# A denoising trunk's prologue: first FFN inputs made per feature chunk on three engines, first products 384 columns wide

## The edit

- The transposed rows are copied from the banks to `hf` while the last `w_ada` slabs are still coming: half of each tile on ScalarE, half on VectorE.
- When the shift is there, two engines modulate the same `hf`, chunk by chunk, for all 384 tokens (two instructions a chunk, one per group): VectorE writes rounded `h_hi`, ScalarE writes fp32 `hm`. `h_lo` is `hm - h_hi`: chunks 0 to 3 on GpSimd, 4 to 7 on VectorE, the latter after the `w_lo` of blocks 0, 1 and 2.
- `w_hi` of blocks 0 and 1 moves from VectorE to ScalarE, that of block 2 from ScalarE to VectorE.
- TensorE's first two blocks are 48 products of 384 columns: 16 with `h_hi` and `w_hi` in step with the chunks, 16 with `w_lo`, 16 with `h_lo` chunk by chunk. Before it was 64 narrower ones and 16 of 384 columns.
- The 8 unread products (identity times ones) ahead of the first products become 2 before each of the last three slabs and 2 after the last turn.

```diff
-UNREAD = 8
+UNREAD = 2
+LATE = 2 * (NT - 1)
+    hm = place("hm", [P, DC, T], F32, span[0])
+    first_high_counts = (2, 3, 5, 6)
...
# TensorE, prologue
             def slab(n, half=half):
+                if half == 3 and n > 0:
+                    unread()
                 pe.wait_ge(ada_first_in[4 * half + n], 16)
                 return ada_first[4 * half + n]
             ada_half(half, 6, slab)
         pe.wait_ge(mods_made, 1)
         ada_turn(0, 7)
-        pe.wait_ge(consts_set, 1)
-        for _ in range(UNREAD):
-            mm(psum[6][:, 0:P], ident, ones[:, :], start=True, stop=True)
-        pe.wait_ge(mods_made, 2)
-        first_tile(0)
+        unread()
+        for c in range(DC):
+            pe.wait_ge(h_low_made if c < 4 else h_high_made, first_high_counts[c % 4])
+            for j in range(2):
+                if c == 0:
+                    pe.wait_ge(w_hi_made, j + 1)
+                    if j == 1:
+                        pe.wait_ge(mods_made, 2)
+                mm(psum[6 + j][:, 0:T], w_hi[:, j, c * P:(c + 1) * P], h_hi[:, c, :], start=(c == 0), stop=False)
+        for j in range(2):
+            pe.wait_ge(w_lo_made, j + 1)
+            for c in range(DC):
+                mm(psum[6 + j][:, 0:T], w_lo[:, j, c * P:(c + 1) * P], h_hi[:, c, :], start=False, stop=False)
+        for c in range(DC):
+            if c < LATE:
+                pe.wait_ge(h_lo_made, c + 1)
+            else:
+                pe.wait_ge(h_lo_last, (c - LATE) // 2 + 1)
+            for j in range(2):
+                last = mm(psum[6 + j][:, 0:T], w_hi[:, j, c * P:(c + 1) * P], h_lo[:, c, :], start=False,
+                          stop=(c == DC - 1))
...
# ScalarE, boundary(0)
+                for t in range(NT):
+                    act.wait_ge(hn_turned, 2 * t + 1)
+                    A(hf[:, t, 0:4, :].rearrange("p k n -> p (k n)"), psum[2 * t][:, :], ACT.Copy).then_inc(turn_copied_a, 1)
                 ada_copy(0, 6)
-                for t in range(NT - 1):
-                    modulate(e, t, 0)
-                    modulate(e, t, 1)
-                modulate(e, 2, 1)
-                modulate(e, 2, 0)
+                split(0)
+                split(1)
...
+                for c in range(DC):
+                    for g, ts in enumerate((slice(0, 1), slice(1, NT))):
+                        last = A(hm[:, c, P * ts.start:P * ts.stop].rearrange("p (t n) -> p t n", n=P), hf[:, ts, c, :],
+                                 ACT.Identity, bias=mod[:, c, g:g + 1], scale=s_cols[:, c, g:g + 1])
+                    last.then_inc(chunk_modulated, 1)
...
# VectorE, boundary(0)
-                round_first(0)
+                for t in range(NT):
+                    dve.wait_ge(hn_turned, 2 * t + 2)
+                    V.tensor_copy(hf[:, t, 4:8, :].rearrange("p k n -> p (k n)"), psum[2 * t + 1][:, :]
+                                  ).then_inc(turn_copied_v, 1)
+                ada_add(1, 6)
+                mod_add(0, 7)
...
+                for c in range(DC):
+                    for g, ts in enumerate((slice(0, 1), slice(1, NT))):
+                        last = V.tensor_scalar(h_hi[:, c, P * ts.start:P * ts.stop].rearrange("p (t n) -> p t n", n=P),
+                                               hf[:, ts, c, :], s_cols[:, c, g:g + 1], mod[:, c, g:g + 1],
+                                               ALU.mult, ALU.add)
+                    last.then_inc(h_low_made if c < 4 else h_high_made, 2 - c % 2)
                 split(0)
-                hi_of(e, 0, 0)
-                round_first(1)
-                hi_of(e, 0, 1)
                 split(1)
-                hi_of(e, 1, 0)
-                hi_last(e, 0)
-                hi_of(e, 1, 1)
-                hi_last(e, 1)
-                lo_last(e, 1)
-                lo_last(e, 0)
+                dve.wait_ge(w_hi_made, 2)
+                round_first(2)
+                split(2)
+                for c in range(LATE, DC):
+                    dve.wait_ge(chunk_modulated, c + 1)
...
+                    last = V.tensor_tensor(h_lo[:, c, :], hm[:, c, :], h_hi[:, c, :].bitcast(F32), ALU.subtract)
+                    if c % 2 == 1:
+                        last.then_inc(h_lo_last, 1)
...
# GpSimd, boundary(0)
-                for half in (1, 0):
-                    for t in range(NT - 1):
-                        lo_half(e, t, half)
+                for c in range(LATE):
+                    gp.wait_ge(chunk_modulated, c + 1)
...
+                    G.tensor_tensor(h_lo[:, c, :], hm[:, c, :], h_hi[:, c, :].bitcast(F32),
+                                    ALU.subtract).then_inc(h_lo_made, 1)
```

More of the change, by code:

```diff
@@ L338, in build @@
     h_low_made, h_high_made, h_lo_made = sem("h_low_made"), sem("h_high_made"), sem("h_lo_made")
-    consts_in, consts_set = sem("consts_in"), sem("consts_set")
+    consts_set = sem("consts_set")
     vec_in, x_in = sem("vec_in"), sem("x_in")
@@ L342, in build @@
     cond_made = sem("cond_made")
+    chunk_modulated = sem("chunk_modulated")
+    first_high_counts = (2, 3, 5, 6)
     out_stored = sem("out_stored")
@@ L1657, in _ @@
         first_slabs(range(3))
-        sp.dma_start(base_k[:, :], ins["k_base"]).then_inc(consts_in, 16)
+        sp.dma_start(base_k[:, :], ins["k_base"]).then_inc(vec_in, 16)
         for r0, nr, src in ((CW, 24, W["conv_w"].rearrange("l j (r p) -> (l j r) p", p=P)),
@@ L1733, in first_tile @@
             places = [(k, j) for k in ks for j in range(2)]
-            if s == 0:
-                places = [(k, j) for j in range(2) for k in range(DC)]
             for k, j in places:
@@ L1854, in ffn @@
                 if f == 0:
-                    first_blocks(s, (6, 7))
+                    if s > 0:
+                        first_blocks(s, (6, 7))
                 else:
@@ L1897, in turn @@
             nc.tensor.transpose(psum[bank][:, 0:rows], source, base_k[0:rows, 0:rows]).then_inc(turn_done, 1)
-        pe.wait_ge(consts_in, 16)
-        pe.wait_ge(vec_in, 16 * 11)
+        pe.wait_ge(vec_in, 16 * 12)
         for n, rows in enumerate(VEC_ROWS):
@@ L1906, in _, with unread @@
         pe.wait_ge(cond_made, 3)
+        def unread():
+            for _ in range(UNREAD):
+                mm(psum[0][:, 0:P], ident, ones[:, :], start=True, stop=True)
         for half in range(4):
@@ L1915, in _ @@
                 pe.wait_ge(rows_made, half // 2)
+            if half == 3:
+                pe.wait_ge(consts_set, 1)
+                pe.wait_ge(turn_copied_a, 3 + 1)
             def slab(n, half=half):
+                if half == 3 and n > 0:
+                    unread()
                 pe.wait_ge(ada_first_in[4 * half + n], 16)
@@ L1922, in _ @@
         ada_turn(0, 7)
-        pe.wait_ge(consts_set, 1)
-        for _ in range(UNREAD):
-            mm(psum[6][:, 0:P], ident, ones[:, :], start=True, stop=True)
-        pe.wait_ge(mods_made, 2)
-        first_tile(0)
+        unread()
[19 more added lines that the diff above has]
+                          stop=(c == DC - 1))
+                if c == DC - 1:
+                    last.then_inc(block_done, 1)
         for s in range(N_SUB):
@@ L2065, in boundary @@
                 y_squares(e, 2)
+                for t in range(NT):
+                    act.wait_ge(hn_turned, 2 * t + 1)
+                    A(hf[:, t, 0:4, :].rearrange("p k n -> p (k n)"), psum[2 * t][:, :], ACT.Copy).then_inc(turn_copied_a, 1)
                 ada_copy(0, 6)
-                for t in range(NT - 1):
-                    modulate(e, t, 0)
-                    modulate(e, t, 1)
-                modulate(e, 2, 1)
-                modulate(e, 2, 0)
+                split(0)
+                split(1)
+                act.wait_ge(turn_copied_a, 3 + NT)
+                act.wait_ge(turn_copied_v, 3 + NT)
+                act.wait_ge(s_ready, 1)
+                act.wait_ge(mods_made, 2)
+                for c in range(DC):
[3 more added lines that the diff above has]
+                    last.then_inc(chunk_modulated, 1)
+                act.wait_ge(chunk_modulated, DC)
+                act.sem_inc(hf_low, NT)
+                act.sem_inc(hf_high, NT)
+                act.wait_ge(w_hi_made, 3)
             if e < N_SUB:
-                for b in range(2, 6):
+                for b in range(2 if e > 0 else 3, 6):
                     split(first_block[e] + b)
@@ L2284, in boundary @@
                     normed(e, t)
-                for u in (1, 0):
-                    ada_add(2 * u + 1, 6)
-                    mod_add(u, 7)
-                round_first(0)
+                ada_add(3, 6)
+                mod_add(1, 7)
+                for t in range(NT):
[4 more added lines that the diff above has]
+                mod_add(0, 7)
+                dve.wait_ge(s_ready, 1)
+                dve.wait_ge(mods_made, 2)
+                dve.wait_ge(turn_copied_a, 3 + NT)
+                dve.wait_ge(turn_copied_v, 3 + NT)
+                for c in range(DC):
[4 more added lines that the diff above has]
```

(24 more changed lines are left out.)

## The computation

```python
def rmsnorm(x, g):
    xf = x.astype(jnp.float32)
    y = xf * lax.rsqrt(jnp.mean(xf * xf, axis=-1, keepdims=True) + EPS)
    return y.astype(x.dtype) * g

def adaln(cond, w, b):
    m = jax.nn.silu(cond) @ w + b
    return [t[:, None, :] for t in jnp.split(m, N_MOD, axis=-1)]

def ffn_sublayer(x, shift, scale, gate, g_pre, g_post, w_in, w_out):
    h = modulate(rmsnorm(x, g_pre), shift, scale)      # x * (1 + scale) + shift
    a, b = jnp.split(h @ w_in, 2, axis=-1)             # 1024 -> 2 x 2816
    h = (jax.nn.silu(a) * b) @ w_out
    return x + FFN_RES * gate * rmsnorm(h, g_post)
```

## Where the time went without the edit

| | us |
|---|---|
| time before, median of 3 runs (3008.97 to 3010.02) | 3009.32 |
| the profiled execution's own time | 3009.04 |
| its span in the trace | 3007.2 |
| TensorE busy (matmuls) | 2956.2 (98%) |
| VectorE busy | 2209.8 (73%) |
| ScalarE busy | 1152.2 (38%) |
| GpSimd busy | 561.6 (19%) |

### Its profile

How to read it: one execution, slowest core, us unless ns; L and a number is a source line. 1 busy time by engine, 2 the same in 40 slices (tenths; PEclk the granted TensorE clock), 3 DMA queues, 4 the chain that set the end, 5 groups by cost and what they waited for, 6 DMA issues and landing times.

```text
span 3007.2 us, 46610 instructions
## 1 busy us (share of the span) xinstructions
PE 2956.2 (98%) x18194; PEld 2749.9 (91%) x18194; DVE 2209.8 (73%) x2897; ACT 1152.2 (38%) x1966; POOL 561.6 (19%) x586
## 2 busy tenths in 40 slices
PE   7999999999999999999999999999999999999999
PEld 6999889999999998999899999979999999889998
DVE  6888678887987657888888576768888888775444
ACT  4222664223322424222422365553224222664222
POOL 1111112112111112111211144631112111211001
PEclk9999999999999999999999999999999999999999
DMA  9667445665665445766566443337675766333443
GB/s 306 211 215 215 140 91 187 212 211 170 217 213 175 119 128 173 223 213 199 178 213 201 134 118 104 95 99 231 211 216 181 220 212 197 112 81 114 127 128 95
DMA packets 589696, 517.76 MB, mean 172 GB/s; under 512 B 66773, under 2 KB 523046, under 8 KB 587686
## 3 DMA queue, kind: packets, MB, share of 16 engines
q1 hardware_dynamic: 588918, 514.53, 56.6%
q10 hardware_dynamic: 560, 0.25, 0.0%
HBM read 510.37 MB, written 4.33 MB: 171 GB/s over the span
## 4 chain that ended last, share of the span: by engine, by line
PE 91%; issue 4%; DVE 2%; POOL 1%; ACT 1%; DMA 1%; SPq 0%; DVEq 0%; POOLq 0%; another core or an unknown queue 0%; ACTq 0%
PE bank L1698 19%; PE bank L1700 19%; PE bank L1699 19%; PE bank L1752 9%; PE bank L1751 9%; PE bank L1750 9%; PE bank L1725 1%; PE bank L619 1%; PE bank L1715 1%; PE bank L644 1%; DVE h_hi L2266 1%; DMA ada_first<-w_ada 1%; DVE h_lo L2276 0%; POOL hg_kr L1497 0%; PE bank L1783 0%
## 5 line engine op out<-in xcount | busy, mean ns | idle before, releaser
L1698 PE MATMUL bank<-h_hi,w_hi 128*128 128x384 f32 x3328 | 1120.6, 337 | 0.0
L1700 PE MATMUL bank<-h_hi,w_lo 128*128 128x384 f32 x3328 | 1114.6, 335 | 0.0
L1699 PE MATMUL bank<-h_lo,w_hi 128*128 128x384 f32 x3328 | 1113.8, 335 | 0.0
L1947 ACT ACTIVATE w_hi<-raw 128x1024 fp32r<-128x1024 f32 x646 | 681.1, 1064 | 1020.1 <-PE bank L1700 481.6
L2109 DVE TENSOR_TENSOR w_lo<-raw,w_hi 128x1024 fp32r<-128x1024 f32 x648 | 810.4, 1274 | 310.9 <-ACT w_hi L1947 305.7
L1698 PEld LDWEIGHTS bank<-h_hi,w_hi 128*128 128x128 f32 x3328 | 625.3, 188 | 10.9 <-ACT tmp L1966 1.6
L1699 PEld LDWEIGHTS bank<-h_lo,w_hi 128*128 128x128 f32 x3328 | 625.4, 188 | 6.1
L1700 PEld LDWEIGHTS bank<-h_hi,w_lo 128*128 128x128 f32 x3328 | 625.2, 188 | 0.0
L2136 DVE SCALAR_TENSOR_TENSOR fold<-ada_raw,cond,fold 128x1024 f32<-128x1024 f32 x462 | 616.4, 1390 | 0.1
L2455 POOL TENSOR_TENSOR h_lo<-tmp,h_hi 128x384 fp32r<-128x384 f32 x176 | 250.2, 1421 | 1762.9 <-DVE h_hi L2180 1762.9
L1752 PE MATMUL bank<-w_hi,h_lo 128*128 128x512 f32 x1056 | 414.0, 392 | 0.0
(11 more groups left out here) (204 smaller groups left out, 2420.1 us busy)
## 6 DMA issues: line engine op xcount, KB each, us to landing
raw<-w_ffn_in SPq DMA_DIRECT2D x352, 512.0 KB, 5.0
ada_raw<-w_ada SPq DMA_DIRECT2D x264, 512.0 KB, 4.2
raw<-w_ffn_out SPq DMA_DIRECT2D x176, 512.0 KB, 4.8
raw<-w_hgrn_in SPq DMA_DIRECT2D x40, 512.0 KB, 4.0
g_rows<-g_dram SPq DMA_DIRECT2D x12, 1024.0 KB, 6.7
raw<-w_attn_qkv SPq DMA_DIRECT2D x24, 512.0 KB, 5.5
raw<-w_conv_in SPq DMA_DIRECT2D x24, 512.0 KB, 4.9
ada_first<-w_ada SPq DMA_DIRECT2D x16, 512.0 KB, 11.0
```

The lines of the kernel that those rows point to most:

```text
L1698: mm(out, wh, h_hi[:, k, :], start=(k == 0), stop=False)
L1699: mm(out, wh, h_lo[:, k, :], start=False, stop=False)
L1700: last = mm(out, wl, h_hi[:, k, :], start=False, stop=(k == DC - 1))
L1947: A(w_hi[:, b % RING, :], raw[:, b % RAW, :], ACT.Copy).then_inc(w_hi_made, 1)
```

## On the chip

Run time stayed within half a per cent, up by 0.42%.

The changed kernel takes 3021.22 us (median of 5 runs, 3018.51 to 3023.44) where the kernel before takes 3009.32 us (median of 5 runs, 3006.22 to 3010.42). The ratio is 1.0042 with a 95% interval of 1.0029 to 1.0055: it is about 12.6 us slower. In the trace the span goes from 3007.2 to 3019.4 us.

What follows compares the result with a forecast made beforehand. The last w_ada slab was to set the start (shift at 32.45 us) and VectorE the pace: its queue to 43.3 us, then 4 x 0.183 us, stream near 44.0 instead of 46.71. Gain 2.7 us: 3006.6 us, range 3004.0 to 3009.6.

Steps and rivals of the forecast that it cites:

- the stage behind the shift: From the complete shift at 32.45 us to the steady stream of blocks: stream to begin near 44.0 instead of 46.71 us.
- The start: Last w_ada slab: sets the shift at 32.45 us, unmoved; the change acts only in the 14.3 us from there.
- copying the transposed rows out of the banks: Before the shift: the copies fall into time in which VectorE and ScalarE waited anyway, so they cost nothing.
- TensorE keeps to the end: Steady stream to kernel end: TensorE works without a gap, so the 2.7 us gain at the stream's start lasts.
- set the pace: Between shift and stream: VectorE's queue keeps the stream from its best start of 41.7 us, holding it to near 44.0.
- `w_lo` of two blocks: VectorE's queue behind h_hi, blocks 0 and 1: 1.215 us each, ending at 38.5 us.
- rounding and `w_lo` of block 2: VectorE's queue after blocks 0 and 1: about 0.7 and 1.2 us, ending at 40.5 us.
- four chunks of `h_lo`: Last in VectorE's queue before the final products: 0.7 us a chunk, ending at 43.3 us.
- The mis-sized term: First in VectorE's queue after the shift: eight h_hi chunks of 384 columns, about 0.45 us each, ending at 36.1 us.
- The rival that was named: Clock at 0.50 through TensorE's 48 wide products: stream begins about 50.6 us, kernel 3013.2 us; thought unlikely, no separate chance.
- The best possible start: TensorE's 48 wide products at 0.183 us need at least 8.8 us: stream at 41.7 us at best, 5 us earlier.

## Looking back

### Why the prediction was wrong

The prediction was 3006.6 us, a gain of 2.7 us; the kernel takes 3021.22 us, 1.0042 (1.0029 to 1.0055) of the time before. The main cause is the filler of unread products, which the change runs twelve times among the products of three `w_ada` slabs: it delays the shift, on which everything behind it waits, by 10.5 us. The rest of the change brought no gain to set against this; the stage behind the shift grew by another 3.4 us.

**The start: the prediction held that the change acts only behind the finished shift, at 32.45 us, with the slabs where they were.** This step failed. It took the unread products as spread over the slabs, two ahead of each, and gave them no time of their own. But the function they sit in is evaluated once for each of a slab's four products. Twelve times TensorE does a pair of unread products (0.64 us) and then one slab product alone (0.55 us): 12 x 1.19 = 14.3 us for three slabs, where the half product of all four slabs took 4.6 us before, waits for slabs included. The shift came at 42.95 us, 10.5 us late. That this is the cause was shown from both sides. The kernel before with only these twelve pairs takes 3019.98 us against 3007.46, ratio 1.0041, as much as the whole change. The changed kernel with one pair of unread products ahead of each slab (three pairs) has its shift at 32.19 us, its stream 10.0 us sooner, and takes 3014.14 us, ratio 1.0023. The two sides do not give the same share. Put into the kernel before, the twelve pairs cost 12.5 us, some 2 of them in a longer stage behind the shift. Taking them out of the changed kernel gave back only 5.7 us by the ratios: 2.6 of the 10.0 us were lost again at the head of the stream, where the clock was 0.50, and the rest of the difference stays open. With one pair a slab the rest of the change still costs 6.7 us.

The prediction also said that copying the transposed rows out of the banks falls into waiting time, and that held: with no unread products among the slabs the shift came at 32.42 us, as before. So did its expectation that TensorE keeps to the end what the start of the stream brings: in the changed kernel the stream starts 13.9 us later and the span is 12.2 us longer.

The cost of a pair is not only its own time. Before, a slab's four products took 0.64 us together, from the start of the first to the end of the last. Between unread products a single one takes 0.62 us, and 0.55 us pass from its start to that of the next pair. The Trainium skill, "TensorE: Matmul & The Clock Gate", section "Part 3: Packing small matmuls — row/col tiling", says that products of small output height placed in different column groups of the array run at the same time; by that section the trace agrees, 0.64 us for four where one alone takes 0.62 us. With a full-width product between them this overlap is gone, as the 0.55 us of each show.

**The stage behind the shift: 11.5 us forecast, 17.7 us measured, 14.3 us before.** VectorE did set the pace up to the last products, as said, and the other terms of its queue were good or generous: `w_lo` of two blocks 2.35 us (forecast 2.4), rounding and `w_lo` of block 2 1.86 us (1.9), four chunks of `h_lo` 1.96 us (2.8). Of the 6.2 us by which the stage missed the forecast, 4.0 are `h_hi` and 2.4 a wait of TensorE told further down. The mis-sized term is `h_hi`: 3.6 us forecast, 7.55 measured. It was sized from 512-column instructions of 482 ns, 0.45 us a chunk where width alone would give 0.36, and so allowed too little for the part that does not shrink with the width: 128 columns take 0.34 us and 256 take 0.41 us. And it left out GpSimd. An `h_hi` instruction that meets a GpSimd subtraction of 1.0 us takes 1.0 to 1.1 us. With GpSimd held back until `h_hi` was done it took 4.72 us, against 7.90 in the same kernel with GpSimd alongside. So about 1.1 us of the miss is the fixed part and about 2.8 us GpSimd. The trace of the kernel before held the warning:

```profile
36.08 2.19 POOL L2419 TENSOR_TENSOR h_lo<-hf,h_hi 128x512 fp32r<-128x512 f32 x1 [11.25 <-DVE h_hi L2255]
37.05 1.51 DVE L2255 CAST h_hi<-hf 128x512 fp32r<-128x512 f32 x1
...
40.09 1.36 DVE L2266 TENSOR_SCALAR h_hi<-bank,s_cols,mod 128x128 fp32r<-128x128 f32 x4
40.25 4.25 POOL L2419 TENSOR_TENSOR h_lo<-hf,h_hi 128x512 fp32r<-128x512 f32 x3 [1.98 <-DVE h_hi L2255]
```

A cast of `h_hi` from SBUF took 1.51 us beside GpSimd, where the same cast took 0.42 us without it. The last tile's `h_hi`, read from PSUM, went on at 0.34 us an instruction with GpSimd running. In the changed kernel all of it is read from SBUF. The Trainium skill, "SBUF — State Buffer", section "Who interferes with whom", states that VectorE and GpSimd share a pair of SBUF ports, which one instruction holds to its end while the other waits, and that `tensor_scalar`, the operation of `h_hi` here, can be among those that ask for it; by that section the trace agrees, 1.0 to 1.1 us beside a subtraction of 1.0 us and 0.34 to 0.41 us without one.

**What the sum left out.** `w_lo` of blocks 0 and 1 now comes behind all of `h_hi`, 7.6 us behind the shift, and only then do their buffers take the next loads: the first is issued 8.8 us behind the shift (51.76 us), where it was 1.9 us before (34.34 us). Block 5 landed at 59.17 us, ScalarE stood at it ahead of the first read of bank 6, and TensorE, done with the 48 products at 58.23 us, waited until 60.66. The forecast had no such wait. With one pair of unread products a slab this wait was 3.45 us, and behind it the clock was 0.50 for the first 5 us of the stream. With block 5 moved behind that read as well, the wait was 0.4 us, the stream began at a clock of 1.00, and the time was 3010.32 us instead of 3014.14, on the same chip.

**The rival that was named, a halved clock through all 48 products,** held in part: the clock was 0.50 from about 46.5 to 53 us in the changed kernel, behind waits of TensorE for chunks (1.35 us up to 46.32 us), but not through all 48 products. It is not what made the 12.6 us: the 16 products with `w_lo` took 3.67 us there, against 3.07 at a clock of 1.00. In the mended kernels it weighs more: 2.6 us at the head of the stream with one pair a slab, and with block 5 moved 5.14 us for these 16 products.

The best possible start was also read a little long: 0.183 us a product averages over products of several widths, and those of 384 columns start every 0.174 us in the stream. This changes the 8.8 us for 48 products to 8.4 and nothing in the outcome.

So with one pair of unread products a slab, block 5 moved and GpSimd held back, the kernel comes to 1.0008 (0.9998 to 1.0017): no variant of the per-chunk stage was shown to be faster than the kernel before. Whether another order of `w_lo` and `h_hi` on VectorE would win was not tried.

### What to carry to other kernels

Count how often a helper is evaluated before pricing what is put into it: an operation "ahead of a slab" that sits in an accessor runs at each use. A filler on TensorE is free only while nothing else could run there; between products that overlap it costs their overlap as well. When work moves from PSUM to SBUF on VectorE, ask what GpSimd does at that moment, and when work moves ahead in VectorE's queue, ask which buffers now come free later.

### What the runs showed of the hardware

Four 32-row products in different column groups took 0.64 us together; with full-width products between them each took 0.62 us, and a unit of a pair and one such product 1.19 us. VectorE's 128- and 256-column instructions from SBUF took 0.34 and 0.41 us, and 1.0 to 1.2 us when a GpSimd subtraction ran. VectorE's own subtractions of 384 columns met the same: four took 1.96 us alone and 4.38 us beside GpSimd's, whose four took 8.16 us instead of 4.31. With one pair of unread products a slab the granted clock was 0.50 in the first 5 us of the stream, behind a wait of 3.45 us; with that wait taken down to 0.4 us it was 1.00.
